# Gated feed-forwards in pieces of 8, 8 and 6 inner tiles, with seven-product output projections

## What was changed

The gated feed-forwards go in pieces of 8, 8 and 6 inner tiles; the silu half of the first four tiles of the next piece is computed ahead of the output of a piece. The outputs of the first two pieces go by seven products (four groups each), for which each pair of inner tiles gets the four forms, rounded and split like its values. The third piece's output is plain; its first two groups leave their last block of inner tiles for the end (`tied`). The gated input groups by seven products become 13 of 22 in the first and 18 of 22 in each of the other three feed-forwards, those of the plain feed-forward 12 of 16. Weight buffers beyond the first three are 6 instead of 8.

```diff
-MORE_RAW = 8
-PLAIN_FIRST = {"ffn1_in0": (8, 0), "ffn2_in0": (3, 0), "ffn1_in1": (3, 0), "ffn2_in1": (3, 0), "mlp_in": (3, 0, 0)}
-PLAIN_LAST = {"mlp_in": 2}
+MORE_RAW = 6
+PAIRED = 8
+PAIR = 3 * (S // 2) + 2 * S
+PLAIN_FIRST = {"ffn1_in0": (8, 0), "ffn2_in0": (3, 0), "ffn1_in1": (3, 0), "ffn2_in1": (3, 0), "mlp_in": (4, 0, 0)}
+PLAIN_LAST = {"mlp_in": 0}
...
+def visits(n_k, groups, tied):
+    each = [[(g, k0, nk) for k0, nk in unit_blocks(n_k, len(tiles))] for g, tiles in enumerate(groups)]
+    if tied:
+        each[:2] = [each[0][:-1] + each[1][:-1], each[0][-1:] + each[1][-1:]]
+    return [visit for part in each for visit in part]
...
+def gated_pieces(n_hidden):
+    return [(a, min(PAIRED, n_hidden - a)) for a in range(0, n_hidden, PAIRED)]
+
+def gated_steps(n_hidden):
+    pieces, steps = gated_pieces(n_hidden), []
+    for p, (first, n) in enumerate(pieces):
+        for q, j in enumerate(range(first, first + n, 2)):
+            if not p or q >= 2:
+                steps.append(("in", [j, j + 1], p))
+            steps.append(("in", [n_hidden + j, n_hidden + j + 1], p))
+        if p + 1 < len(pieces):
+            then = pieces[p + 1][0]
+            steps += [("in", [j, j + 1], p + 1) for j in (then, then + 2)]
+        steps.append(("out", None, p))
+    return steps
...
+            def forms():
+                st["pair_form"] = self.add("pair_form", 4)
+                self.item("pair_forms", st=st, hid_units=self.hid_open)
+                st["hi"] = self.add("hid_hi")
+                self.item("pair_high", st=st, hid_units=self.hid_open)
+                if closing:
+                    middle()
+                else:
+                    self.later.append(middle)
+            def middle():
+                st["form_high"], st["lo"] = self.add("hid_hi"), self.add("hid_lo")
+                self.item("pair_form_high", st=st)
+                self.item("pair_low", st=st)
...
+            def end():
+                st["form_low"] = self.add("hid_lo")
+                self.item("pair_form_low", st=st)
+                self.hid.ready[j] = self.hid.ready[j + 1] = st["form_low"]
...
+            if paired:
+                assert sorted(self.hid.ready) == list(range(n))
+                for j in range(0, DT, 2):
+                    places = self.tmp.take_pair()
+                    self.seven_products(w_out, self.hid, dict(ring="tmp", b=places[0].b, places=places),
+                                        lambda st, j=j, finish_residual=finish_residual: finish_residual(st, j))
...
+                elif kind == "pair_high":
+                    st = it["st"]
...
+                    act.activation(pair_hi[:, st["pair"], PAIR_VALUES], pair_values(st["out"]),
+                                   ACT.Copy).then_inc(S_["hid_hi"], 1)
+                elif kind == "pair_form_high":
...
+                    act.activation(pair_hi[:, st["pair"], cut], pair_raw[:, st["pair"], cut],
+                                   ACT.Copy).then_inc(S_["hid_hi"], 1)
...
+                elif kind == "pair_forms":
...
+                    dve.tensor_tensor(raws[:, pair_form("difference")], first[:, RIGHT], last[:, RIGHT],
+                                      ALU.subtract).then_inc(S_["pair_form"], 1)
+                    dve.tensor_tensor(raws[:, pair_form("third")], first[:, LEFT], first[:, RIGHT],
+                                      ALU.subtract).then_inc(S_["pair_form"], 1)
+                    dve.wait_ge(S_["pair_form"], made + 1)
+                    dve.tensor_tensor(raws[:, pair_form("second")], raws[:, pair_form("difference")], first[:, LEFT],
+                                      ALU.subtract).then_inc(S_["pair_form"], 1)
+                    dve.wait_ge(S_["pair_form"], made + 3)
+                    dve.tensor_tensor(raws[:, pair_form("fourth")], last[:, LEFT], raws[:, pair_form("second")],
+                                      ALU.add).then_inc(S_["pair_form"], 1)
...
+                elif kind == "finish_residual":
...
+                    dve.tensor_tensor(pair, pair, rstd_twice, ALU.mult).then_inc(S_["rooted"], 1)
+                    dve.wait_ge(S_["rooted"], st["rooted"])
+                    dve.scalar_tensor_tensor(x, pair, it["scale"], x, ALU.mult, ALU.add).then_inc(S_["dve_evict"], 1)
```

More of the change, by code:

```diff
@@ L92, in by_products, with plain_steps @@
     return [PLAIN_FIRST[name][piece] <= i < n_groups - PLAIN_LAST.get(name, 1) for i in range(n_groups)]
[L95 to L99, removed]
+def gated_pieces(n_hidden):
[12 more added lines that the diff above has]
+    return steps
+def plain_steps(n_hidden):
+    steps = []
+    for p, (first, n) in enumerate(ffn_pieces(n_hidden)):
+        steps += [("in", g, p) for g in pairs(first, n)] + [("out", None, p)]
+    return steps
 LAST_ON_POOL = (2, 5)
@@ L248, in flush, with gemm @@
             fn()
[L250 to L258, removed]
+    def gemm(self, name, n_k, groups, src, evict, first_k=0, n=S, rows=None, tok=None, fresh=True, more=0, tied=False):
+        held = [None] * len(groups)
+        for g, k0, nk in visits(n_k, groups, tied):
+                tiles = groups[g]
+                n_out = len(tiles) if rows is None else tok
+                banks, others = held[g] if held[g] else (None, None)
                 i = self.units()
@@ L275, in gemm @@
                 if k0 == 0:
-                    banks = self.bank_over.take(2, True)
+                    banks = self.bank_over.take(2, not (tied and g == 2))
                     beat["bank_over"] = self.bank_over.overs(banks)
@@ L280, in gemm @@
                         beat["order"], beat["others_over"] = [2, 3, 0, 1], self.bank_over.overs(others)
+                held[g] = banks, others
                 beat["banks"] = others + banks if wide_rows else banks
-                if fresh and g == self.groups - 1 and tiles is groups[0]:
+                if fresh and g == 0:
                     beat["new_k"] = {first_k + k0 + k: src.ready[first_k + k0 + k] for k in range(nk)}
@@ L319, in gemm, with finish @@
                     self.left.popleft()()
[L320 to L325, removed]
+                if k0 + nk < n_k:
+                    continue
+                outs = [(tiles[o] if rows is None else (tiles[0], o), o) for o in range(2 if wide_rows else 0, n_out)]
+                def finish(outs=outs, units=units, banks=banks):
+                    evict(outs, units if rows is None else ("unit_used", units), banks)
+                self.waiting.append(finish)
     def load(self, i, name, at, cols, more=0, row=0, plus=None):
@@ L363, in close_banks, with product_beat @@
         self.many_banks = False
-    def product_beat(self, pieces, products):
+    def product_beat(self, src, pieces, products):
         i = self.units()
@@ L404, in weight_sums, with seven_products @@
             beat["split_end"] += 1
-    def seven_products(self, name, out, finish):
+    def seven_products(self, name, src, out, finish):
         if not self.many_banks:
             self.open_banks()
-        self.groups += 1
         i = self.units()
@@ L451, in third @@
         def third():
-            self.product_beat([piece(0, second, 0, None)], [product("third", 0, sums, False, "u2")])
+            self.product_beat(src, [piece(0, second, 0, None)], [product("third", 0, sums, False, "u2")])
             def after_third(units=self.units()):
@@ L617, in load_tables @@
     def load_tables(self, l):
-        self.item("load_tables", l=l, gated=self.now("gated")[1])
+        self.item("load_tables", l=l, gated=self.now("gated")[1], units=self.inp.through)
     def feed_forward(self, w_in, w_out, n_hidden, gated, scale, after, tables=None, out_groups=None, before_last=None):
         made = False
-        for piece, (first, n) in enumerate(ffn_pieces(n_hidden)):
+        pieces = gated_pieces(n_hidden) if gated else ffn_pieces(n_hidden)
+        steps = gated_steps(n_hidden) if gated else plain_steps(n_hidden)
@@ new lines, in feed_forward, with pair_steps @@
+        held, awaiting = {}, set()
+        seven = []
+        for p in range(1 if gated else len(pieces)):
+            of = [step for step in steps if step[0] == "in" and (gated or step[2] == p)]
+            seven += by_products(w_in, p, len(of))
+        n_in = 0
+        self.hid_open = self.hid.through
+        self.hid.ready = {}
+        def pair_steps(st, j, closing):
+            def forms():
[11 more added lines that the diff above has]
+                self.item("pair_low", st=st)
+                for place in st["out"]["places"]:
+                    place.over_at("hid_lo", st["lo"])
+                self.later.append(end)
+            def end():
+                st["form_low"] = self.add("hid_lo")
+                self.item("pair_form_low", st=st)
+                self.hid.ready[j] = self.hid.ready[j + 1] = st["form_low"]
+            self.later.append(forms)
@@ L623, in feed_forward, with evict_in @@
+        for kind, tiles, piece in steps:
```

(101 more changed lines are left out.)

87 lines of the change are left out of this document (62 added, 25 removed).

## What the kernel has to compute

```python
D_MODEL, SEQ, DEPTH, D_FF, D_FF_2 = 1024, 512, 2, 2816, 4096

def swiglu(h, w_in, w_out):
    gu = h @ w_in
    a, b = gu[..., :D_FF], gu[..., D_FF:]
    return (jax.nn.silu(a) * b) @ w_out

for l in range(DEPTH):
    x = x + 0.5 * swiglu(rmsnorm(x, norm_ffn1[l]), w_ffn1_in[l], w_ffn1_out[l])
    h = rmsnorm(x, norm_mix[l])
    x = x + mixing_sublayer(h, ...)
    x = x + 0.5 * swiglu(rmsnorm(x, norm_ffn2[l]), w_ffn2_in[l], w_ffn2_out[l])
...
    hm = _rmsnorm(x, g_mlp)
    x = x + jnp.square(jax.nn.relu(hm @ w_mlp_in)) @ w_mlp_out
```

## The kernel as it stood

| | kernel before |
|---|---|
| median of 3 runs | 3078.05 us |
| profiled execution, its own time | 3077.97 us |
| its span in the profile | 3076.2 us |
| TensorE (PE) busy | 3054.9 us, 99% |
| PE weight load (PEld) busy | 2605.5 us, 85% |
| VectorE (DVE) busy | 1840.8 us, 60% |
| ScalarE (ACT) busy | 1323.1 us, 43% |
| GpSimd (POOL) busy | 374.6 us, 12% |
| HBM, read and written over the span | 117 GB/s |
| chain that ended last | PE 97%, DVE 1%, ACT 1%, issue 1% |

### Profiler output for the unedited kernel

How to read it: one execution, slowest core, us unless ns; L and a number is a source line. 1 busy time by engine, 2 the same in 40 slices (tenths; PEclk the granted TensorE clock), 3 DMA queues, 4 the chain that set the end, 5 groups by cost and what they waited for, 6 DMA issues and landing times.

```text
span 3076.2 us, 42866 instructions
## 1 busy us (share of the span) xinstructions
PE 3054.9 (99%) x16854; PEld 2605.5 (85%) x16854; DVE 1840.8 (60%) x2946; ACT 1323.1 (43%) x2035; POOL 374.6 (12%) x363
## 2 busy tenths in 40 slices
PE   9999999999999999999999999999999999999998
PEld 7889887788989989898877789999788877888886
DVE  6647636565856677475455557657756555564564
ACT  5425335434534445253344335435556433352332
POOL 0010104102101020011031021010301000110001
PEclk9999999999999999999999999999999999999999
DMA  6254321223726354553221226364322232334242
GB/s 212 73 155 134 134 89 69 76 82 118 210 100 183 97 154 131 151 151 127 89 76 69 76 89 187 108 178 121 114 98 88 86 100 100 100 107 154 70 135 73
DMA packets 126184, 358.59 MB, mean 117 GB/s; under 512 B 14544, under 2 KB 25168, under 8 KB 125276
## 3 DMA queue, kind: packets, MB, share of 16 engines
q1 hardware_dynamic: 105824, 319.14, 30.0%
q0 software_dynamic: 20160, 36.71, 7.0%
HBM read 353.64 MB, written 5.29 MB: 117 GB/s over the span
## 4 chain that ended last, share of the span: by engine, by line
PE 97%; DVE 1%; ACT 1%; issue 1%; DMA 0%; SPq 0%; POOL 0%; POOLq 0%; DVEq 0%; ACTq 0%
PE bank L2044 65%; PE bank L2073 13%; PE score_ps L2073 6%; PE out_ps L2073 3%; PE score_ps L2044 2%; PE out_ps L2044 1%; PE score_ps L1871 1%; PE out_ps L1904 1%; PE turn_ps L1882 1%; PE out_ps L1923 1%; PE score_ps L1913 1%; PE score_ps L1945 1%; PE score_ps L1995 0%; PE turn_ps L1891 0%; DVE w_lo L2561 0%
## 5 line engine op out<-in xcount | busy, mean ns | idle before, releaser
L2561 DVE TENSOR_TENSOR w_lo<-raw,w_hi 128x1024 fp32r<-128x1024 f32 (+1 forms) x378 | 465.7, 1233 | 603.0 <-ACT w_hi L2106 601.1
L2106 ACT ACTIVATE w_hi<-raw 128x1024 fp32r<-128x1024 f32 (+1 forms) x378 | 383.3, 1016 | 603.3 <-PE bank L2044 503.0
L2044 PE MATMUL bank<-in_hi,w_hi 128*128 128x512 f32 x1544 | 626.9, 406 | 3.2 <-DVE silu_t L2860 1.8
L2044 PE MATMUL bank<-in_hi,w_lo 128*128 128x512 f32 x1544 | 603.1, 391 | 0.0
L2044 PE MATMUL bank<-in_lo,w_hi 128*128 128x512 f32 x1544 | 602.8, 390 | 0.0
L2044 PEld LDWEIGHTS bank<-in_hi,w_hi 128*128 128x128 f32 x1544 | 290.2, 188 | 84.0 <-issue 20.9
L2044 PEld LDWEIGHTS bank<-in_hi,w_lo 128*128 128x128 f32 x1544 | 289.8, 188 | 63.2
L2044 PE MATMUL bank<-hid_hi,w_hi 128*128 128x512 f32 x872 | 339.7, 390 | 1.3 <-DVE hid_lo L2906 1.3
L2044 PE MATMUL bank<-hid_lo,w_hi 128*128 128x512 f32 x872 | 339.4, 389 | 0.0
L2044 PEld LDWEIGHTS bank<-in_lo,w_hi 128*128 128x128 f32 x1544 | 290.6, 188 | 57.5 <-issue 2.4
L2044 PE MATMUL bank<-hid_hi,w_lo 128*128 128x512 f32 x872 | 339.2, 389 | 0.0
(11 more groups left out here) (462 smaller groups left out, 6014.1 us busy)
## 6 DMA issues: line engine op xcount, KB each, us to landing
raw_more<-w_ffn_in SPq DMA_DIRECT2D x128, 512.0 KB, 5.3
raw<-w_mix SPq DMA_DIRECT2D x90, 512.0 KB, 3.2
raw<-w_ffn_out SPq DMA_DIRECT2D x80, 512.0 KB, 3.3
raw<-w_mixb SPq DMA_DIRECT2D x58, 512.0 KB, 3.3
raw_more<-w_ffn_in POOLq DMA_DIRECT2D x97, 256.0 KB, 4.4
raw<-w_ffn_in SPq DMA_DIRECT2D x47, 512.0 KB, 4.3
raw<-w_mlp_out SPq DMA_DIRECT2D x28, 512.0 KB, 3.3
raw_more<-w_ffn_in SPq DMA_DIRECT2D x42, 256.0 KB, 4.4
```

What stands on the lines that cost most here:

```text
L2044: mm = pe.matmul(ps, lhs, rhs, start=first and step == 0, stop=last and step == 2, skip_group_check=True)
L2106: act.activation(w_hi[:, i % SPLIT, cut], raw_at(ld)[:, cut], ACT.Copy).then_inc(S_["hi_split"], 1)
L2561: dve.tensor_tensor(w_lo[:, i % SPLIT, cut], raw_at(ld)[:, cut], w_hi[:, i % SPLIT, cut].bitcast(F32), ALU.subtract).then_inc(S_["lo_split ...
```

## Forecast, written ahead of the run

PE was taken to bound the kernel nearly everywhere (busy 99% of the span). From 3078 us, 33 us come off PE and some 4 to 5 us of waits are added: 3049 us, between 3041 and 3066 us.

## Timing with the edit

New time over old: 1.0216, so slower.

| | before | after |
|---|---|---|
| median of 4 runs | 3077.99 us | 3144.36 us (3140.97 to 3147.03) |
| ratio to before | | 1.0216, 95% interval 1.0203 to 1.0228 |
| PE outside its busy time (span less busy) | 21.3 us | 86.6 us |

A forecast was written before the change was run, and what follows sets the result against it.

The forecast's parts named there:

- PE's saving: In 32 gated output groups and 9 input groups, 84 smaller matmuls replace 48: 0.81 us less each, 33 us off PE.
- It stays under 10 us in 10: In the output groups DVE multiplies and adds 2 x 1.22 us each, yet its work stays under 10 us in 10.
- only 4 to 5 us of waits: Some low parts and combinations come late from DVE: 4 to 5 us over the 41 groups and the joints of pieces.
- The rival named in the prediction: DVE falls behind in all seven-product stretches: 1 us wait per 111 groups gives 3156 us, half 3100; slower by over 0.2%: 0.05.

## Looking back

### Why the prediction was wrong

The forecast was 3049 us against 3144 us measured.

- **PE's saving: right in kind.** Forecast: 41 groups change from 48 matmuls of 512 columns (10.89 us) to 84 of 256 (10.08 us), 33 us in all. The count is right, and with a third pair of result buffers the output groups do run at 84 matmuls in 10.08 us (169 in 20 us). Of the 29 us of it that belong to the gated feed-forwards, 14.7 us show there once the two big waits are out of the way (1406.8 to 1392.1 us), and 5.3 us show in the plain one.
- **"It stays under 10 us in 10", so only 4 to 5 us of waits: the step that failed.** VectorE's (DVE's) work had been added up over a group and compared with TensorE's (PE's) time, and as an average it does fit: 17.5 us busy in 20. What had not been asked is which buffer each result holds, what the engines that work in order have queued behind a wait, and how much falls due at once at the end of a piece. The price is 3144 - 3045 = 99 us and not 4 to 5 us; in the profiled run TensorE's idle time alone grew by 65.3 us.
- **The main cause, the two pairs of `tmp`.** Each output group by seven products keeps a pair of `tmp` tiles until VectorE has scaled it and added it to the residual; there are two pairs, so ScalarE's copy for a new group waits 3.8 us for the group but one before, with the next weights behind it, and TensorE pauses in every group: 11.08 us instead of 10.08. With a third pair alone the kernel took 3106.0 us; with one weight buffer less, which had made the room for it, and nothing else it took 3142.4 us. So 36.3 us hang on it, the largest part that was priced. With all outputs plain again the kernel took 3104.5 us: the output half of the change costs 40 us as it stands, and about breaks even with a third pair.
- **The last pair's forms.** The outputs can't start before the four sums of the last pair of inner tiles are made, rounded and split, among the work of other groups. TensorE pauses 3.0 us for them at seven pieces, and at five of these its granted clock then falls to half. With ScalarE's rounding put one beat later the kernel took 3145.7 us: the pause, now of 2.7 us, comes at the low part, 10.8 us behind the gated values, and VectorE is busy for 9.6 of these 10.8 us. So here VectorE's work does not fit for some microseconds. With these forms left out, on top of the third pair, the kernel took 3075.9 us: 30.1 us less.
- **The ends.** Pieces of 8, 8 and 6 have a last output of 6 inner tiles, 8.2 us of TensorE for each pair of output tiles against 7.9 us of VectorE with the norm: nothing is left to catch up, and the mixing stages, whose code is unchanged, take 16.3 us longer. With plain outputs and the piece of 8 last, the first two of them are at their time before (394.1 and 395.1 us). The third is not (526.0 against 519.4 us); that part stays open.
- **The sum.** 3078 - 33 + 36 + 30 = 3111 us; the remaining 33 us to 3144 us are what the kernel with the third pair and without the last forms still lacks against 3045 us (31 us, of which 15.8 us in the mixing stages), and the 2 us between the medians with and without the sixth weight buffer, which are within the spread of the runs. About 15 us of it in the gated feed-forwards are not taken apart further; shorter waits (0.4 to 0.6 us at group starts), a wait of 2.5 us for weights and half-clock stretches are seen there.
- **The rival named in the prediction**, VectorE falling behind in all 111 groups by seven products with 1 us of wait for each (3100 to 3156 us), has the measured time in its range, but in part by luck. In the output groups the size is right (1.0 us each) and the reason wrong: the wait goes when VectorE has *more* to do per microsecond (17.48 us busy in 20 instead of 16.70). In the input groups there is as a rule no such wait. At the ends of the pieces its reason does hold.

On gaps like those of the output groups, the Trainium skill says on the page "Perfetto Trace Analysis", section "Optimization Strategy": a gap that repeats evenly on the engine that should be saturated can mean that SBUF or PSUM holds too few buffers for the next tile. By that rule, the trace agrees: 0.67 us every 11.08 us, gone with one more pair. The Trainium skill's page "PSUM — Partial Sum Buffer", section "Engine vs sequencer instructions", calls the queues of ScalarE and VectorE strict FIFO; the trace agrees here too, where ACT's copy waits behind the rounding of forms that come 2.69 us later.

### What to carry to other kernels

Before work is moved from a saturated engine to others, count not only their busy time but how long each result holds its buffer, and compare that with the number of buffers times the period: two pairs at one group each 10 us did not cover a result that was still being added to the residual when the next but one group had its first product ready. The engine named in the main engine's wait need not be the cause: here TensorE waited 0.67 us for VectorE, VectorE for ScalarE, and ScalarE 3.77 us for a buffer. Look at what an in-order engine has queued behind each new wait, and at what falls due at once before each joint, not only at the average between joints. And when pieces are cut smaller, compare the other engines' work per output tile with the main engine's in the *shortest* piece.

### What the runs showed of the hardware

- A pause of PE can cost more than its length. After a pause of 3.0 us the granted clock was 0.50 for the next 6 us and 28 matmuls ran where 50 would have; after one of 2.0 us and one of 0.7 us it was 0.57 over 4 us. Other pauses of the same lengths left it at 1.00 (3.0 us at 1001 and 1364 us, 2.0 and 0.7 us at 1137 and 1499 us). Taken over the seven of 3.0 us, pause, restart and clock together were 30.1 / 7 = 4.3 us each.
- A pause of 0.67 us cost 1.00 us (a group of 11.08 us instead of 10.08).
- Some DVE operations took up to twice as long where GpSimd added tiles at the same time: `w_lo` of 1024 columns 2.09 us instead of 1.23, `in_lo` 1.32 instead of 0.75, in the kernel before; 2.07 and 1.34 us after. That the one causes the other was not tested.
- PE's busy time is no measure of work done: 3052.3 us after against 3054.9 us before, though the matmuls, at the paces of the traces, are 33 us less.
